# Token scaling on ScalarE in block order, a ranking in fewer operations, and a last expert step cut by columns

## What was changed

- ScalarE scales the tokens by their root, a half of the columns at a time, and writes `hn` with each block of 512 columns turned from (p r) to (r p); the gather reads 128 adjacent columns for a weight load instead of every fourth. VectorE's scaling of `hn` is gone.
- A ranking writes its two comparisons into one array and sums both in one reduction; the addition and the limit's own operation are gone, and the limit goes into the operations that use the rank. Two small operations come in for `r_gsel` and `r_sel`, and the mask is written by two operations instead of one.
- The last weight step of the last quad is loaded by columns: the first half holds columns 0 to 511 of all four experts, the second the rest. TensorE uses and scatters the first half before it waits for the second. ScalarE copies both halves of the last result. The last quad of VectorE and ScalarE stands outside their loops.
- The first weight block of the fox layer comes as one 1 MB piece and two of 0.5 MB. The transposes of the first half of `x_res` wait for the first half alone. The splits of the fox layer's first units and of its tokens alternate unit by unit on ScalarE and VectorE.

```diff
 TURN = MOE_STEPS // 2
+LAST_BANKS = (5, 0, 3, 1)
 LATER_RING = [j for j in range(MOE_STEPS) if LATER_BUFFERS[j] == "ring"]
...
+            if c == STEPS_DOWN - 1:
+                return [(halves[n].rearrange("p (e f) -> p e f", e=QUAD), last_v[q, c][:, :, n * BLK:(n + 1) * BLK]) for n in (0, 1)]
             return [(halves[h].rearrange("p (e f) -> p e f", e=QUAD // 2), last_v[q, c][:, 2 * h:2 * h + 2, :]) for h in (0, 1)]
...
+            def put_behind_experts(n, w, col):
+                i = n % SLOTS
+                sp.wait_ge(*released(n - SLOTS))
+                slot, v = slot_whole(i), w[:, col:col + BLK].rearrange("(c p) n -> p c n", p=P)
+                sp.dma_start(slot[:, 0:4, :], v[:, 0:4, :]).then_inc(s["columns_loaded"], 16)
+                for c in (4, 6):
+                    sp.dma_start(slot[:, c:c + 2, :], v[:, c:c + 2, :]).then_inc(ready[i], 16)
             def put_block(n, w, col):
...
                     if l == "fox0" and i == 1:
-                        sp.wait_ge(s["moe_done"], 1)
+                        sp.wait_ge(s["moe_done"], 2)
                     if l == "ssd" and i == 0:
                         put_first(w_of[l], col)
+                    elif l == "fox0" and i == 0:
+                        put_behind_experts(RING_BASE[l] + i, w_of[l], col)
                     else:
...
                         sp.sem_inc(s["sp_turn"], 1)
-                        for dst, src in (moe_loads(halves, q, j) if j < MOE_STEPS - 2 else last_loads(halves, q, j - STEPS_UP)):
-                            sp.dma_start(dst, src).then_inc(done, 16)
+                        loads = moe_loads(halves, q, j) if j < MOE_STEPS - 2 else last_loads(halves, q, j - STEPS_UP)
+                        for h, (dst, src) in enumerate(loads):
+                            sp.dma_start(dst, src).then_inc(s["last_columns"] if (j, h) == (MOE_STEPS - 1, 0) else done, 16)
...
                 if name == "fox0":
-                    high(n + 3)
-                    x_highs(name, range(4))
-                    act.wait_ge(s["moe_done"], 1)
+                    for b in range(4):
+                        high(n + min(b, 2) + 1)
+                        x_highs(name, (b,))
+                    act.wait_ge(s["moe_done"], 2)
                     for t in range(NT):
...
             router_copy(1)
+            act.wait_ge(s["rstd_ready"], ROOTS.index("moe") + 1)
+            for b in (0, 1):
+                for t in range(NT):
+                    c = slice(b * BLK, (b + 1) * BLK)
+                    af(hn[:, t, c].rearrange("q (r p) -> q r p", r=4), x_res[:, t, c].rearrange("q (p r) -> q r p", r=4), ACT.Copy,
+                       scale=ss[:, 4 + t:5 + t]).then_inc(s["hn_ready"], 1)
             act.wait_ge(s["rt_step"], 1)
...
             x.then_inc(s["rt_step"], 1)
-            def act_quad(it, used, base):
+            def act_quad(it, used, base, last=False):
                 act.wait_ge(used, base + STEPS_UP - 2)
...
                 af(m_ht, bank[2][:], ACT.Copy, scale=0.5).then_inc(s["moe_htc"], 1)
-                act.wait_ge(used, base + MOE_STEPS)
+                act.wait_ge(used, base + MOE_STEPS - 1)
                 af(m_y[:, 0, :], bank[3][:], ACT.Copy).then_inc(s["moe_ya"], 1)
+                if last:
+                    act.wait_ge(used, base + MOE_STEPS)
+                    af(m_y[:, 1, :], bank[4][:], ACT.Copy).then_inc(s["moe_yd"], 1)
             for name in ("moe_gtc", "moe_htc"):
                 act.sem_inc(s[name], 1)
             act.wait_ge(s["rt_passes"], 1)
             passes = act.value_load(count_i[0:1, 0:1], min_val=1, max_val=T // CAP)
-            with act.Fori(0, NQ) as q:
+            with act.Fori(0, NQ - 1) as q:
                 act_quad(q, s["ring_used"], q * MOE_STEPS)
+            act_quad(NQ - 1, s["ring_used"], (NQ - 1) * MOE_STEPS, True)
             with act.If(passes > 1):
...
                 token_scale("moe")
-                for t in range(NT):
-                    v.tensor_scalar(hn[:, t, :], x_res[:, t, :], ss[:, 4 + t:5 + t], None,
-                                    ALU.mult)
...
-            def rank(x, n, limit, dst):
-                c1, c2 = (c[:, 0:NT * n * n].rearrange("p (t i j) -> p t i j", t=NT, i=n) for c in (r_c1, r_c2))
+            def rank(x, n, dst):
+                c = r_c[:, 0:NT * n * 2 * n].rearrange("p (t i j) -> p t i j", t=NT, i=n)
+                c1, c2 = c[:, :, :, 0:n], c[:, :, :, n:2 * n]
                 other = x.unsqueeze(2).to_broadcast([P, NT, n, n])
                 own = x.unsqueeze(3).to_broadcast([P, NT, n, n])
+                link(v.tensor_tensor(c2, other, own, ALU.is_equal))
                 v.tensor_tensor(c1, other, own, ALU.is_gt)
-                link(v.tensor_tensor(c2, other, own, ALU.is_equal))
                 link(v.tensor_tensor(c2, c2, earlier[:, 0:n, 0:n].unsqueeze(1).to_broadcast([P, NT, n, n]), ALU.mult))
-                link(v.tensor_tensor(c1, c1, c2, ALU.add))
-                link(v.tensor_reduce(dst, c1, AX.X, ALU.add))
-                link(v.tensor_scalar(dst, dst, limit - 0.5, None, ALU.is_lt))
+                link(v.tensor_reduce(dst, c, AX.X, ALU.add))
             gl, el = r_lg[:, :, 0:NG], r_lg[:, :, NG:NG + NE].rearrange("p t (g e) -> p t g e", g=NG)
             grid = [P, NT, NG, EPG]
-            rank(gl, NG, 1, r_gsel)
+            rank(gl, NG, r_gp)
             in_group = r_gsel.unsqueeze(3).to_broadcast(grid)
-            link(v.tensor_tensor(r_prod, el, in_group, ALU.mult))
+            link(v.scalar_tensor_tensor(out=r_prod, in0=r_gp.unsqueeze(3).to_broadcast(grid), scalar=0.5, in1=el,
+                                        op0=ALU.is_lt, op1=ALU.mult))
+            v.tensor_scalar(r_gsel, r_gp, 0.5, None, ALU.is_lt)
             link(v.tensor_reduce(r_es, r_prod.rearrange("p t g e -> p t e g"), AX.X, ALU.add))
-            rank(r_es, EPG, 2, r_sel)
-            v.tensor_tensor(r_mask.rearrange("p t (g e) -> p t g e", g=NG), r_sel.unsqueeze(2).to_broadcast(grid),
-                            in_group, ALU.mult).then_inc(s["rt_mask"], 1)
+            rank(r_es, EPG, r_ep)
+            for t in range(NT):
+                x = v.scalar_tensor_tensor(out=r_mask[:, t, :].rearrange("p (g e) -> p g e", g=NG),
+                                           in0=r_ep[:, t, :].unsqueeze(1).to_broadcast([P, NG, EPG]), scalar=1.5,
+                                           in1=in_group[:, t], op0=ALU.is_lt, op1=ALU.mult)
+            x.then_inc(s["rt_mask"], 1)
+            v.tensor_scalar(r_sel, r_ep, 1.5, None, ALU.is_lt)
             v.tensor_reduce(r_n[:, :, 0:1], gl, AX.X, ALU.max, negate=True)
...
                 return
+            def last_quad_end():
+                for n in (0, 1):
+                    for t in range(NT):
+                        dve.wait_ge(s["moe_scat"], (NQ - 1) * 4 + 2 * n + t + 1)
+                        dst = x_res[:, t, n * BLK:(n + 1) * BLK]
+                        x = v.tensor_tensor(dst, bank[LAST_BANKS[2 * t + n]][:], dst, ALU.add)
+                    if n == 0:
+                        x.then_inc(s["moe_done"], 1)
+                x.then_inc(s["moe_acc"], 1)
...
             passes = dve.value_load(count_i[0:1, 0:1], min_val=1, max_val=T // CAP)
-            with dve.Fori(0, NQ) as q:
+            with dve.Fori(0, NQ - 1) as q:
                 dve_quad(q, q, q, s["ring_used"], q * MOE_STEPS)
                 dve_quad_end(q, s["ring_used"], q * MOE_STEPS)
+            dve_quad(NQ - 1, NQ - 1, NQ - 1, s["ring_used"], (NQ - 1) * MOE_STEPS)
+            last_quad_end()
             with dve.If(passes > 1):
                 with dve.Fori(1, passes) as p:
                     for t in range(NT):
                         x = v.tensor_scalar(r_pm[:, t, :], r_pm[:, t, :], -float(CAP), None, ALU.add)
-                    x.then_inc(s["pass_chain"], 1)
-                    dve.wait_ge(s["pass_chain"], p)
+                    x.then_inc(s["rt_passes"], 1)
+                    dve.wait_ge(s["rt_passes"], p + 1)
                     select_tokens(0)
...
                 if name == "fox0":
-                    low(n + 2)
-                    x_lows(name, range(4))
-                    low(n + 3)
+                    for b in range(4):
+                        x_lows(name, (b,))
+                        low(n + min(b, 2) + 1)
                     final_norm_tokens()
...
                     elif name == "fox0":
-                        pe.wait_ge(s["moe_done"], 1)
+                        pe.wait_ge(s["moe_done"], half + 1)
                     else:
...
                 pe.wait_ge(s["moe_acc"], acc)
+                pe.wait_ge(s["hn_ready"], 2 * (max(ks) // 4) + 2)
                 for k in ks:
                     for t in range(NT):
-                        own = slice(4 * P * (k // 4) + k % 4, 4 * P * (k // 4 + 1), 4)
-                        x = mm(b4(5 + k // 4)[:, k % 4, :], hn[:, t, own], m_S[:, t, :],
```

(72 more changed lines are left out.)

## The program it belongs to

```python
def hierarchical_moe(hn, w_router_group, w_router_expert, w_gate, w_up, w_down):
    g_logits = tokens @ w_router_group                      # 4 groups
    g_idx = argmax(g_logits); g_w = softmax(g_logits)[g_idx]
    e_sel = einsum("nd,gde->nge", tokens, w_router_expert)[g_idx]   # 8 experts in a group
    top_v, top_i = lax.top_k(e_sel, 2)
    gates = g_w * softmax(top_v)
    ...                                                     # rows sorted by expert
    ys = (silu(xb @ w_gate[e]) * (xb @ w_up[e])) @ w_down[e]
    return zeros.at[row_token].add(ys * row_gate)
def first_block(...):
    h = h + hybrid_mixer(rmsnorm(h, norm_mix), ...)
    h = h + hierarchical_moe(rmsnorm(h, norm_ffn), ...)
    return rmsnorm(h, final_norm)
def second_block(x, ...):          # fox, gla, gdn, fox
    x = x + mixer(rms_norm(x, norm_w[layer]), ...)
```

## Baseline

| what | value |
|---|---|
| median of the runs | 1260.39 us |
| the profiled execution: span | 1257.1 us |
| PE busy | 1100.1 us, 88% |
| DVE busy | 645.1 us, 51% |
| ACT busy | 441.2 us, 35% |
| DMA, HBM read | 312.52 MB, mean 250 GB/s |
| DMA rate, slices 9 to 21 of 40 | 355 to 423 GB/s |
| chain that ended last | PE 64%, DMA 24%, DVE 5%, ACT 3% |

### Profiler output for the unedited kernel

How to read it: one execution, slowest core, us unless ns; L and a number is a source line. 1 busy time by engine, 2 the same in 40 slices (tenths; PEclk the granted TensorE clock), 3 DMA queues, 4 the chain that set the end, 5 groups by cost and what they waited for, 6 DMA issues and landing times.

```text
span 1257.1 us, 19033 instructions
## 1 busy us (share of the span) xinstructions
PE 1100.1 (88%) x7747; PEld 824.4 (66%) x7747; DVE 645.1 (51%) x1279; ACT 441.2 (35%) x693; POOL 8.3 (1%) x36
## 2 busy tenths in 40 slices
PE   8999989998585767576768999999999999999998
PEld 7999866644141313131325789898779988878896
DVE  6887488511101010101011866867577976666685
ACT  5554434100000000000001656546446663256563
POOL 1000000000000000000000000000000000000000
PEclk9999999999887978887889999999999999999999
DMA  9575345799999999999999975243524550056600
GB/s 296 156 271 202 134 151 201 310 423 421 421 421 421 422 422 422 422 422 422 422 421 355 298 224 182 100 168 134 194 75 139 197 135 4 1 134 211 225 1 34
DMA packets 96727, 314.68 MB, mean 250 GB/s; under 512 B 16900, under 2 KB 19195, under 8 KB 72331
## 3 DMA queue, kind: packets, MB, share of 16 engines
q1 hardware_dynamic: 93584, 310.78, 65.2%
q0 software_dynamic: 352, 2.11, 0.4%
q10 hardware_dynamic: 2714, 0.71, 0.3%
HBM read 312.52 MB, written 1.06 MB: 249 GB/s over the span
## 4 chain that ended last, share of the span: by engine, by line
PE 64%; DMA 24%; DVE 5%; ACT 3%; issue 2%; SPq 2%; ACTq 0%; DVEq 0%
DMA hnT<-in_w_down 13%; DMA hnT<-in_w_gate 11%; PE bank L2360 8%; PE bank L2369 8%; PE bank L2364 8%; PE bank L2342 6%; PE bank L2346 6%; PE bank L2349 6%; PE bank L2667 5%; PE bank L2690 3%; PE bank L2650 1%; SPq L587 1%; PE bank L2275 1%; PE bank L2796 1%; DVE w_l L1271 1%
## 5 line engine op out<-in xcount | busy, mean ns | idle before, releaser
L1271 DVE TENSOR_TENSOR w_l<-ring,w_h 128x1024 fp32r<-128x1024 f32 x204 | 246.2, 1221 | 81.9 <-ACT w_h L721 80.7
L721 ACT ACTIVATE w_h<-ring 128x1024 fp32r<-128x1024 f32 x204 | 213.9, 1057 | 164.0 <-PE bank L2349 84.8
L2360 PE MATMUL bank<-w_h,hnT_h 128*128 128x512 f32 x480 | 135.1, 403 | 6.3 <-ACT hnT_h L816 2.1
L2369 PE MATMUL bank<-w_l,hnT_h 128*128 128x512 f32 x480 | 129.4, 391 | 2.0 <-DVE w_l L1271 2.0
L2364 PE MATMUL bank<-w_h,hnT_l 128*128 128x512 f32 x480 | 128.9, 390 | 0.0
L2667 PE MATMUL bank<-ring,cm 128*32 128x512 f32 x688 | 94.1, 685 | 36.3 <-DMA ring<-in_w_up 35.4
L2369 PEld LDWEIGHTS bank<-w_l,hnT_h 128*128 128x128 f32 x480 | 89.6, 188 | 22.8 <-DVE w_l L1271 3.8
L2360 PEld LDWEIGHTS bank<-w_h,hnT_h 128*128 128x128 f32 x480 | 86.6, 189 | 25.7 <-issue 3.8
L2364 PEld LDWEIGHTS bank<-w_h,hnT_l 128*128 128x128 f32 x480 | 90.2, 188 | 20.0
L1736 DVE SCALAR_TENSOR_TENSOR cm<-cm,bank 128x512 f32<-128x512 f32 x8 | 5.5, 687 | 162.6 <-ACT cm L944 162.6
L2667 PEld LDWEIGHTS bank<-ring,cm 128*32 128x32 f32 x688 | 24.4, 123 | 98.0 <-issue 95.6
(11 more groups left out here) (457 smaller groups left out, 1590.0 us busy)
## 6 DMA issues: line engine op xcount, KB each, us to landing
ring<-in_w_up SPq DMA_DIRECT2D x56, 1024.0 KB, 20.6
ring<-in_w_down SPq DMA_DIRECT2D x34, 1024.0 KB, 18.6
ring<-in_fox_w_in SPq DMA_DIRECT2D x32, 1024.0 KB, 11.7
ring<-in_w_gate SPq DMA_DIRECT2D x30, 1024.0 KB, 17.3
ring<-in_w_in SPq DMA_DIRECT2D x21, 1024.0 KB, 10.3
cm<-in_w_gate SPq DMA_DIRECT2D x16, 1024.0 KB, 16.7
cm<-in_w_down SPq DMA_DIRECT2D x14, 1024.0 KB, 17.6
ring<-in_gla_w_in SPq DMA_DIRECT2D x12, 1024.0 KB, 6.8
```

What stands on the lines that cost most here:

```text
L721: af(part(w_h, u, width), w, ACT.Copy).then_inc(s["high_ready"], 1)
L1271: v.tensor_tensor(part(w_l, u, width), w, part(w_h, u, width).bitcast(F32), ALU.subtract).then_inc(s["low_ready"], 1)
L2360: mm(dst, hnT_h[:, k, tt], wh[:, j, :], start=(first and k == ends[0]), stop=False)
L2369: x = mm(dst, hnT_h[:, k, tt], wl[:, j, :], start=False, stop=(last and k == ends[1]))
```

## Measured

The edit hardly moved the run time (+0.22%).

| | before | after |
|---|---|---|
| median of the runs | 1259.3 us (20 runs) | 1262.42 us (20 runs, 1258.89 to 1266.55) |
| ratio, 95% interval | | 1.0022 [1.0014, 1.0030] |
| the profiled execution | span 1257.1 us | time 1266.55, span 1264.6 us |

The change makes the kernel slower by 0.22%, some 3 us. The profiled execution of after is the slowest of its 20, so of its 7.5 us more span only some 3 us stand for the median. The forecast started from 1260.39 us, the median of three runs before; over 20 runs before took 1259.3 us.

The account below looks back on a forecast made before the run. It took the experts to be bound by transfers at some 422 GB/s, with gains only outside that stretch: 2.35 us at the start plus 2.8 at the end minus 1.2 for shorter rows, 4.0 us, so 1256.4 us, range 1252.8 to 1259.6.

Parts of the forecast that it names:

- VectorE's splits and final norm, which set the next stage, only move with the last addition: Behind the mixture's last addition: splits and norm start only when it ends, so half of the transposes no longer matters.
- The tail's 2.8 us: After the last landing: half of the last step's 1.97 us and half of the scatter's 3.69 us leave the path.
- The first 2.35 us: Start of the experts: mask 0.35 us earlier, first gather 2.0 us shorter on adjacent columns, closing part of a 4.0 us hole.
- Rows of 2 KB, 1.2 us lost: Last 2 MB of weights: about 330 instead of 422 GB/s, 6.4 instead of 5.0 us, about 1.2 us behind the old landing.
- The strongest way to the other side: Smaller pieces at half rate cost 5.0 us, the start hole closes only 0.35 us: 1262.3 us; slower by over 0.2%: 0.07.

## Review

### Why the prediction was wrong

The prediction was 1256.4 us, 0.3% faster, with a range of 1252.8 to 1259.6; the kernel took 1262.42 against 1259.3. The main cause of the loss is the new order in which ScalarE and VectorE split the fox layer's first tokens and weights. Put alone into the kernel before, it made the time 1265.37 us, ratio 1.0049 [1.0035, 1.0063]; taken out of the changed kernel, it brought the time back to 1259.2, ratio 0.9996; and between two kernels that both have the new routing and the old tail, and differ in this order alone, it is 1258.0 against 1262.65.

In the table "norm" is the time from the end of the mixture's last addition to the final norm's first operation, and "small" that to the fox layer's small matmuls. The routing part is ScalarE's token scaling, the gather on adjacent columns and the shorter ranking. Fillers are matmuls whose result nothing reads.

| kernel | ratio | norm us | small us |
|---|---|---|---|
| before | | 6.6 | 27.4 |
| routing part alone | 0.9991 | 6.6 | 27.4 |
| change, old order of splits | 0.9996 | 6.9 | 27.7 |
| new order alone | 1.0049 | 8.5 | 29.3 |
| change, last step in whole rows | 1.0023 | 8.5 | 30.9 |
| change | 1.0022 | 9.2 | 31.6 |
| change, TensorE held busy in its 2.46 us wait | 1.0018 | 9.2 | 30.0 |
| change without the 24 fillers before the last weight step | 1.0005 | 9.3 | 31.6, with a stop of TensorE of 3.86 us |

Every kernel with the new order has the long values, every one with the old order the short ones. The last row has them too, but its last addition comes some 2 us earlier, which makes up for part of the loss.

Point by point:

- *That VectorE's splits and final norm, which set the next stage, only move with the last addition.* This is the step that failed: the new order of the splits stood in the sum at nothing. Their work is the same, but their order is not: VectorE's first operation behind the last addition became a token part that needs ScalarE's high part, which needs the transposes. Before, two weight splits stood there and filled the wait. VectorE stood idle 2.67 us (1.84 where only the order was changed; most of the rest goes with transposes that began 0.88 instead of 0.21 us behind the last addition), the final norm started 1.9 to 2.6 us later behind the last addition than before, and TensorE waited 2.46 us for the low part of its fifth weight unit, where it had waited 1.51. With the clock at full level this costs 1.9 us (27.4 to 29.3).
- *The clock was left out.* Behind that 2.46 us wait the granted clock fell from its level of 2.4 GHz to that of 1.2 in two of the profiles with the new order, and groups of four matmuls took 1.7 to 2.0 us instead of 1.07 to 1.20; this adds some 1.6 us (29.3 or 30.0 to 30.9 or 31.6). The windows of before and of the change with whole rows:

```profile
705.00:715.00 10.00, 8.49 (x38) 6.71 (x37) 8.97 (x19) 5.13 (x7) 0.00 (x0) 1.00 0.95 325
```

```profile
705.00:710.00 5.00, 2.96 (x7) 2.41 (x8) 4.86 (x9) 1.72 (x3) 0.00 (x0) 0.71 1.04 327
```

  The Trainium skill, "TensorE: Matmul & The Clock Gate", section "Part 1: The HAM clock gate", says that being throttled is the default state and that activity releases it, and that where the change of level falls varies from run to run for one and the same kernel. The traces fit this, though from two kernels and not one: the same wait of 2.46 us ended at half clock in the changed kernel's profile (1.72 us for the next four matmuls) and at full clock where the order alone was changed (1.19).
- *The tail's 2.8 us, half of the last step and half of the scatter off the path.* This term brought nothing in the time. The last weight step was cut by columns so that TensorE could use and scatter one half while the other was on its way. The halves landed about 678.4 and 681.5 us in the changed kernel's trace (issued 656.37 and 657.57, to landing 22.0 and 23.9), but TensorE was in its fillers until 682.12, so both lay ready before it used the first, and then each half paid its own matmuls, copy and scatter: 8.8 us from the last landing to the last addition, against 7.4 before. Part of the 8.8 is the clock: here the fillers took 3.84 us, and in the two other profiles with the cut, where they took 2.79, it is 7.4 us as before. Without the fillers it is 5.6 us, so the cut then gives 1.8 of the 2.8, and the ratio was 1.0005 with the new order of splits still in. Between the kernels with and without the cut, both with the old splits, the ratios are 0.9996 and 0.9991, no difference that can be told.
- *The first 2.35 us: the mask 0.35, the gather 2.0.* The mechanism held, with 0.66 and 1.95 us in the trace of after; the queue restarted 2.6 us earlier. A gather's weight load took 192 ns on average instead of 329. Counted from the router, the last addition ended 1.8 to 2.3 us earlier in the three profiles with this part in which fillers ran at full clock at both places. In the time the routing part alone brought 1.1 us, with an interval from 2.4 us gain to nothing. The Trainium skill, "SBUF — State Buffer", section "Door 1: The DMA port swizzle", says that SBUF is read in lines of 16 bytes and that each step to a new line pays; the gather's old step of four f32 is 16 bytes, and the trace agrees, with 4.00 us for 16 records against 2.05 on adjacent columns. Where the same note lets f32 be strided by up to four for free, the measurement decides: a step of exactly four was not free here.
- *Rows of 2 KB, 1.2 us lost.* The last steps came at 411 GB/s over 660 to 675 us against 417 before. The last half landed 455.9 to 457.2 us behind the router in the four profiles with the cut, and 456.6 with whole rows: no loss that can be told. The rate of about 330 GB/s that the term rests on did not come.
- *The strongest way to the other side* gave 1262.3 us, near the measured time, but by slow transfers (half the full rate) and a gather that gains nothing. Neither happened; the agreement is chance.

What stays open is the rest of the clock. In the gdn layer, whose code the change doesn't touch, some profiles have a stretch at half clock, which takes up to 3.5 us. Of before, of the new order alone and of the change with whole rows:

```profile
1060.00:1110.00 50.00, 44.71 (x445) 39.12 (x442) 36.65 (x91) 14.27 (x25) 0.00 (x0) 1.00 0.08 16
```

```profile
1060.00:1110.00 50.00, 44.71 (x461) 39.27 (x458) 36.73 (x91) 14.37 (x26) 0.00 (x0) 1.00 0.06 13
```

```profile
1060.00:1110.00 50.00, 45.60 (x433) 40.69 (x429) 33.39 (x88) 12.71 (x23) 0.00 (x0) 0.90 0.01 2
```

It is 0.90 as well in the changed kernel, in the one with TensorE held busy and in the one with the old splits, which isn't slower than before in its median, and 0.97 with the routing part alone and without the fillers. So in this stretch the clock fell in all six profiles of kernels with the routing part and in neither of the two without it. The time from the small matmuls to the end goes with it: 538.9 us in both profiles at 1.00, 540.4 and 540.8 at 0.97, and 542.4 to 543.3 at 0.90. This is a place where the routing part's gain can be lost again. With one profile of each kernel it is not shown that the routing part brings the fall, and by what it would is open. The changed kernel's own 20 runs point the same way: the 9 with a mean granted clock of 0.934 to 0.937 took 1262.45 to 1266.55 us, 1264.2 on average, the 11 with 0.939 and 0.940 took 1258.89 to 1262.54, 1260.7 on average.

The new order alone costs 6.1 us in its median while its trace, that of its one fast run, shows 1.9. Falls of the clock behind the 2.46 us wait and in the gdn layer could fill the rest in its other five runs, but none of those was profiled, and their mean clock (0.942 to 0.947) doesn't set them apart from runs of the kernel before. How the loss of 3.1 us divides between VectorE's order and the clock is therefore not settled; that it comes with the order is shown three times, by the ratios 0.9991 to 1.0023, 0.9996 to 1.0022 and 1 to 1.0049.

### What to carry to other kernels

When two engines feed each other in turns, look at what each does at the moment its input isn't there yet: work that needs nothing belongs at the front of the list, and an even alternation can be worse than a block of it, here by 1.9 us, and by another 1.6 in the two profiles in which the clock fell behind the wait. A transfer cut in pieces only helps if the consumer is free when the first piece lands; fillers sized for the whole piece, and a copy and a scatter for each half, ate it. Where work before a saturated transfer stretch is shortened, count the hole in the queue: it sets the most that can be won.

### What the runs showed of the hardware

A weight load of 128 f32 columns at a step of 16 bytes made a gather record 0.25 us (4.00 for 16), on adjacent columns 0.13 us (2.05 for 16); the load itself took 329 and 192 ns on average. One and the same kernel ran 1258.89 to 1266.55 us, with a mean granted clock of 0.939 in the fastest run and 0.934 in the slowest. In the kernel without the fillers TensorE stopped for 3.86 us between two of four like matmuls, while the fox layer's transfers had just been queued and one fetch of instructions was under way in the same stretch; that the fetch was the reason wasn't tried, and the changed kernel had two such fetches between 688 and 698 us and no such stop.
